# A router between attention and experts: residual and mean squares in quarters, logits in four column groups, picks taken from the routing table

### Which function is being tuned?

```python
D_MODEL = 1024; SEQ = 256; CTX_LEN = 256; DEPTH = 2
N_EXPERTS = 8; TOP_K = 2; D_FF = 2816; D_FF_EXPERT = 3584
...
def moe_swiglu(h, w_router, we_gate, we_up, we_down):
    t = h.reshape(-1, D_MODEL)
    logits = (t @ w_router).astype(jnp.float32)
    top_v, top_i = lax.top_k(logits, TOP_K)
    gates = jax.nn.softmax(top_v, axis=-1)
    comb = jnp.sum(jax.nn.one_hot(top_i, N_EXPERTS, dtype=jnp.float32) * gates[..., None], axis=1)
    out = jnp.zeros_like(t)
    for e in range(N_EXPERTS):
        out = out + comb[:, e:e + 1] * swiglu(t, we_gate[e], we_up[e], we_down[e])
    return out.reshape(shp)
...
# layer 1 (of 0 and 1), the latent stream of 256 tokens
h_lat = h_lat + m_lat[:, 2] * (neighbourhood_attention(...) @ w_out_na)
f_lat = modulate(rmsnorm(h_lat, g_ffn), m_lat[:, 3], m_lat[:, 4])
h_lat = h_lat + m_lat[:, 5] * moe_swiglu(f_lat, ...)
return rmsnorm(h_lat, g_final)
```

### What was edited?

The residual is added and its squares are summed by quarters (one token tile, one column half), the first half while the second half of the output projection still runs. The splits of the first two steps of expert 0 move into the same stretch. Each token tile gets its root and its normalised rows by itself, and ScalarE modulates half of the columns. The logits are made transposed, in eight products of 32 zero-padded router columns that lie in four column groups, copied out, and summed over the groups by a product with `foldE`. The two rank comparisons are made over both tiles at once and reduced together. The picks of job 0 read the routing table, ahead of the overflow table; the number of overflow jobs is read into registers later. GpSimd clears the accumulator instead of VectorE.

```diff
-        wr = sb("wr", [P, KD, NE])
+        wr = sb("wr", [P, KD, 32])
+        foldE = sb("foldE", [P, NE])
...
+                    sp.wait_ge(wr_zero, 1)
+                    sp.dma_start(wr[:, :, 0:NE], w_router[0].rearrange("(k p) e -> p k e", p=P)).then_inc(cst_land, 16)
...
+            pool.wait_ge(t_qk, C + AT)
+            pool.memset(acc[:, :, :], 0.0).then_inc(acc_zero, 1)
...
-            norm(NORM_FFN, 1, RES_ATT + 1)
             hi(gu1(0, 0))
+
+            def square_part(n, tt, nh):
+                act.wait_ge(r_res, C + n + 1)
+                cols_ = slice(nh * 512, nh * 512 + 512)
+                act.activation(xn[:, tt, cols_], h_all[:, 1, tt, cols_], ACT.Square,
+                               accum_out=st[:, 2 * nh + tt:2 * nh + tt + 1]).then_inc(r_ss, 1)
+
+            act.wait_ge(gu_used, C + gu1(9).n + 1)
+            square_part(0, 0, 0)
+            square_part(1, 1, 0)
+            hi_half(gu1(1, 0), 0, hi_gu[:, 1, :, :])
+            def root_part(tt):
+                act.wait_ge(r_ms, C + tt + 1)
+                act.activation(st[:, 6 + tt:7 + tt], st[:, 8 + tt:9 + tt], ACT.Sqrt).then_inc(r_sq, 1)
+
+            square_part(2, 0, 1)
+            root_part(0)
+            hi_half(gu1(1, 0), 1, hi_gu[:, 1, :, :])
+            square_part(3, 1, 1)
+            root_part(1)
+            for q in range(2, 4):
+                act.wait_ge(n_tr, C + 4 * NORM_FFN + q + 1)
+                for kk in range(2):
+                    kt = 2 * q + kk
+                    ins = act.activation(aT[:, kt, :], py[:, q, kk * T:kk * T + T], ACT.Identity,
+                                         bias=modT[:, 1, 3, kt, 1:2], scale=gsT[:, 1, 1, kt, 1:2])
+                ins.then_inc(r_a, 1)
+            act.wait_ge(r_lt, C + 1)
+            act.activation(hnat[:, 0, :], ptr[:, 0:T], ACT.Copy).then_inc(r_lc, 1)
             act.wait_ge(r_mx, C + 1)
             for tt in range(TT):
                 act.activation(small[:, 2 + tt, :], small[:, tt, :], ACT.Exp, bias=st[:, 10 + tt:11 + tt]).then_inc(r_ex, 1)
-            hi(gu1(1, 0))
             hi_down(d1(0, 0))
...
+            gathered(0)
             act.wait_ge(r_jobs, C + 1)
             over = act.value_load(jint[0:1, 3:4], min_val=0, max_val=OVER)
-            gathered(0)
...
+            dve.memset(wr[:, :, :], 0.0).then_inc(wr_zero, 1)
...
-            residual(RES_ATT, 1, done=(gu_used, C + GU_MOE))
-            norm(NORM_FFN, 1, 1, 1)
-            dve.memset(acc[:, :, :], 0.0)
+            def picks(j, first=False):
+
+                if not first:
+                    dve.wait_ge(j_gat, j * 2 + C)
+                    dve.wait_ge(j_bt, j + C)
+                col = (lambda a: route[:, a, 0:1]) if first else (lambda a: jobs[:, a, bass.ds(j, 1)])
+                for tt in range(TT):
+                    dve.tensor_scalar(pick[:, tt, :], iota, col(2 + tt), col(tt), ALU.is_equal, ALU.mult)
+                dve.drain()
+                for tt in range(TT):
+                    ins = dve.tensor_scalar(pickg[:, tt, :], pick[:, tt, :], col(4 + tt), None, ALU.mult)
+                ins.then_inc(j_pick, 1)
+
+            def res_part(tt, nh):
+                cols_ = slice(nh * 512, nh * 512 + 512)
+                dve.tensor_tensor(xn[:, tt, cols_], py[:, 2 * tt + nh, :], grow[:, cols_], ALU.mult)
+                dve.drain()
+                dve.tensor_tensor(h_all[:, 1, tt, cols_], h_all[:, 1, tt, cols_], xn[:, tt, cols_], ALU.add).then_inc(r_res, 1)
+
+            def mean_part(tt):
+                dve.wait_ge(r_ss, C + 3 + tt)
+                dve.scalar_tensor_tensor(out=st[:, 8 + tt:9 + tt], in0=st[:, 2 + tt:3 + tt], scalar=1.0 / D, in1=st[:, 4 + tt:5 + tt],
+                                         op0=ALU.mult, op1=ALU.add).then_inc(r_ms, 1)
+
+            def tile_rows(tt):
+                ms, y, t_ = st[:, 8 + tt:9 + tt], st[:, 6 + tt:7 + tt], st[:, 10 + tt:11 + tt]
+                dve.wait_ge(r_sq, C + tt + 1)
+                dve.reciprocal(y, y)
+                dve.drain()
+                dve.tensor_scalar(t_, y, y, ms, ALU.mult, ALU.mult)
+                dve.drain()
+                dve.tensor_scalar(t_, t_, -0.5, 1.5, ALU.mult, ALU.add)
+                dve.drain()
+                dve.tensor_tensor(y, y, t_, ALU.mult)
+                dve.drain()
+                dve.tensor_scalar(xn[:, tt, :], h_all[:, 1, tt, :], y, None, ALU.mult).then_inc(n_xn, 1)
+
+            dve.wait_ge(g_ev, RES_ATT + (C + 1))
+            dve.wait_ge(gu_used, C + GU_L1 + 11)
+            res_part(0, 0)
+            res_part(1, 0)
             lo(gu1(0, 0))
+            dve.wait_ge(y_tile, RES_ATT + (C + 1))
+            res_part(0, 1)
+            lo_half(gu1(1, 0), 0, (hi_gu[:, 1, :, :], lo_gu[:, 1, :, :]))
+            dve.wait_ge(r_ss, C + 2)
+            dve.tensor_scalar(st[:, 4:6], st[:, 0:2], 1.0 / D, EPS, ALU.mult, ALU.add)
+            dve.drain()
+            mean_part(0)
+            dve.wait_ge(gu_used, C + GU_MOE)
+            res_part(1, 1)
+            tile_rows(0)
+            mean_part(1)
+            tile_rows(1)
+            for q in range(2):
+                norm_mod(NORM_FFN, q, 1, 1, 1, py[:, q, :])
+            lo_half(gu1(1, 0), 1, (hi_gu[:, 1, :, :], lo_gu[:, 1, :, :]))
 
 
             dve.wait_ge(r_lg, C + 1)
             dve.tensor_copy(small[:, 0:2, :], pm[:, 0:2 * NE].rearrange("p (a e) -> p a e", a=TT))
             dve.drain()
+            four = [P, TT, NE, NE]
+            l_j, l_i = small[:, 0:2, None, :].to_broadcast(four), small[:, 0:2, :, None].to_broadcast(four)
+            equal = sg[:, 0, 0:P].rearrange("p (a e j) -> p a e j", a=TT, e=NE)
+            above = sg[:, 1, 0:P].rearrange("p (a e j) -> p a e j", a=TT, e=NE)
+            dve.tensor_tensor(equal, l_j, l_i, ALU.is_equal)
+            dve.tensor_tensor(above, l_j, l_i, ALU.is_gt)
             dve.tensor_reduce(st[:, 8:10], small[:, 0:2, :], AXX, ALU.max)
             dve.drain()
+            dve.tensor_tensor(equal, equal, low8[:, None, :, :].to_broadcast(four), ALU.mult)
             dve.tensor_scalar(st[:, 10:12], st[:, 8:10], -1.0, None, ALU.mult).then_inc(r_mx, 1)
-
-            cmp16 = sg[:, 0, 0:TT * NE * NE].rearrange("p (a e) -> p a e", e=NE)
-            for tt in range(TT):
-                l_ = small[:, tt, :]
-                dve.tensor_tensor(cmp16[:, tt * NE:tt * NE + NE, :], l_[:, None, :].to_broadcast([P, NE, NE]),
-                                  l_[:, :, None].to_broadcast([P, NE, NE]), ALU.is_equal)
             dve.drain()
-            for tt in range(TT):
-                dve.tensor_tensor(cmp16[:, tt * NE:tt * NE + NE, :], cmp16[:, tt * NE:tt * NE + NE, :], low8[:, :, :], ALU.mult)
+            dve.tensor_tensor(equal, equal, above, ALU.add)
             dve.drain()
-            rank = small[:, 4:8, :].rearrange("p a e -> p (a e)")
-            dve.tensor_reduce(rank[:, 0:TT * NE], cmp16, AXX, ALU.add)
-            dve.drain()
-            for tt in range(TT):
-                l_ = small[:, tt, :]
-                dve.tensor_tensor(cmp16[:, tt * NE:tt * NE + NE, :], l_[:, None, :].to_broadcast([P, NE, NE]),
-                                  l_[:, :, None].to_broadcast([P, NE, NE]), ALU.is_gt)
-            dve.drain()
-            dve.tensor_reduce(rank[:, TT * NE:2 * TT * NE], cmp16, AXX, ALU.add)
-            dve.drain()
-            dve.tensor_tensor(small[:, 4:6, :], small[:, 4:6, :], small[:, 6:8, :], ALU.add)
+            dve.tensor_reduce(small[:, 4:6, :].rearrange("p a e -> p (a e)"), sg[:, 0, 0:P].rearrange("p (n j) -> p n j", j=NE), AXX, ALU.add)
             dve.drain()
             dve.tensor_scalar(route[:, 0:TT, :], small[:, 4:6, :], TOPK - 0.5, None, ALU.is_lt)
...
+            picks(0, True)
...
-            dve.wait_ge(r_jobs, C + 1)
-            over = dve.value_load(jint[0:1, 3:4], min_val=0, max_val=OVER)
-
-            def picks(j, first=False):
-
-                if not first:
-                    dve.wait_ge(j_gat, j * 2 + C)
-                    dve.wait_ge(j_bt, j + C)
-                for tt in range(TT):
-                    dve.tensor_scalar(pick[:, tt, :], iota, jobs[:, 2 + tt, bass.ds(j, 1)],
-                                      jobs[:, tt, bass.ds(j, 1)], ALU.is_equal, ALU.mult)
-                dve.drain()
-                for tt in range(TT):
-                    ins = dve.tensor_scalar(pickg[:, tt, :], pick[:, tt, :], jobs[:, 4 + tt, bass.ds(j, 1)], None, ALU.mult)
-                ins.then_inc(j_pick, 1)
...
-            picks(0, True)
-            lo_half(gu1(1, 0), 0)
             gathered(0)
             gates_back(0)
-            lo_half(gu1(1, 0), 1)
             lo_down(d1(0, 0))
+            dve.wait_ge(r_jobs, C + 1)
+            over = dve.value_load(jint[0:1, 3:4], min_val=0, max_val=OVER)
+            dve.wait_ge(acc_zero, 1)
...
-            pe.wait_ge(n_a, C + 4 * (NORM_FFN + 1))
+            for kt in range(KD):
+                if kt % 2 == 0:
```

(31 more changed lines are left out.)

### Where does the old version spend its time?

The page is one execution under the profiler, slowest core; times in us unless marked ns, Lnnn a source line. Parts: engine busy times, 40 slices in busy tenths (PEclk is TensorE's granted clock), DMA queues, the critical chain, the costliest instruction groups (busy, mean ns, idle before and its releaser), DMA issues.

```text
span 2075.1 us, 28076 instructions
## 1 busy us (share of the span) xinstructions
PE 1966.8 (95%) x9754; PEld 1587.7 (77%) x9754; DVE 1457.5 (70%) x1443; ACT 1162.8 (56%) x1062; POOL 44.6 (2%) x45
## 2 busy tenths in 40 slices
PE   4999999999999989779999999999999999999995
PEld 2678777777888978667778788787877878788784
DVE  3453644354555456468898888988889888888885
ACT  3232434344334455247677676776767767677673
POOL 0000120000000012000000000000000000000000
PEclk7999999999999999779999999999999999999998
DMA  8652687867653542449999999999999999999992
GB/s 311 226 177 84 240 305 269 291 210 263 223 183 116 180 126 48 141 163 366 342 333 366 315 366 346 336 367 318 367 343 338 366 315 366 314 368 367 323 366 81
DMA packets 419995, 566.80 MB, mean 273 GB/s; under 512 B 33378, under 2 KB 337184, under 8 KB 419936
## 3 DMA queue, kind: packets, MB, share of 16 engines
q1 hardware_dynamic: 418720, 561.95, 79.8%
q0 software_dynamic: 1216, 4.02, 0.5%
HBM read 560.87 MB, written 5.04 MB: 273 GB/s over the span
## 4 chain that ended last, share of the span: by engine, by line
PE 89%; DVE 4%; DMA 2%; issue 2%; ACT 2%; DVEq 1%; SPq 1%; ACTq 0%
PE pg L1346 17%; PE pg L1348 17%; PE pg L1347 17%; PE py L1346 9%; PE py L1348 9%; PE py L1347 9%; PE turn_mix L1334 2%; PE py L1696 2%; PE turn_mix L1641 2%; PE py L1725 2%; PE turn_mix L1434 1%; DMA raw_gu<-in_w_mod_dram 1%; DVE lo_gu L818 1%; PE turn_mix L1341 1%; DMA raw_gu<-in_we_up_dram 1%
## 5 line engine op out<-in xcount | busy, mean ns | idle before, releaser
L818 DVE TENSOR_TENSOR lo_gu<-raw_gu,hi_gu 128x2048 fp32r<-128x2048 f32 x330 | 754.2, 2290 | 292.3 <-ACT hi_gu L509 288.0
L509 ACT ACTIVATE hi_gu<-raw_gu 128x2048 fp32r<-128x2048 f32 x330 | 629.0, 1911 | 134.6 <-DMA raw_gu<-in_w_ff_up_dram 75.5
L1346 PE MATMUL pg<-hi_gu,a_hi 128*128 128x512 f32 x1368 | 552.5, 404 | 7.1 <-DVE a_lo L868 2.9
L1348 PE MATMUL pg<-lo_gu,a_hi 128*128 128x512 f32 x1368 | 536.4, 392 | 0.0
L1347 PE MATMUL pg<-hi_gu,a_lo 128*128 128x512 f32 x1368 | 535.5, 391 | 0.0
L826 DVE TENSOR_TENSOR lo_d<-raw_d,hi_d 128x2048 fp32r<-128x2048 f32 x148 | 339.7, 2295 | 27.9 <-ACT hi_d L524 26.3
L524 ACT ACTIVATE hi_d<-raw_d 128x2048 fp32r<-128x2048 f32 x148 | 283.2, 1914 | 72.6 <-PE py L1348 72.1
L1346 PEld LDWEIGHTS pg<-hi_gu,a_hi 128*128 128x128 f32 x1368 | 258.1, 189 | 71.6 <-issue 19.2
L1348 PEld LDWEIGHTS pg<-lo_gu,a_hi 128*128 128x128 f32 x1368 | 257.9, 189 | 55.4
L1347 PEld LDWEIGHTS pg<-hi_gu,a_lo 128*128 128x128 f32 x1368 | 258.5, 189 | 51.2 <-issue 1.9
L1346 PE MATMUL py<-hi_d,hT 128*128 128x512 f32 x680 | 269.9, 397 | 12.6 <-DVE hT L932 12.6
(11 more groups left out here) (231 smaller groups left out, 1759.4 us busy)
## 6 DMA issues: line engine op xcount, KB each, us to landing
raw_gu<-in_we_gate_dram SPq DMA_DIRECT2D x252, 512.0 KB, 7.7
raw_gu<-in_we_up_dram SPq DMA_DIRECT2D x252, 512.0 KB, 8.8
raw_d<-in_we_down_dram SPq DMA_DIRECT2D x126, 1024.0 KB, 6.8
raw_gu<-in_w_mod_dram SPq DMA_DIRECT2D x96, 512.0 KB, 5.8
raw_gu<-in_w_ff_gate_dram SPq DMA_DIRECT2D x44, 512.0 KB, 7.6
raw_gu<-in_w_ff_up_dram SPq DMA_DIRECT2D x44, 512.0 KB, 8.8
raw_d<-in_w_ff_down_dram SPq DMA_DIRECT2D x22, 1024.0 KB, 10.4
raw_gu<-in_w_qkv_dram SPq DMA_DIRECT2D x40, 512.0 KB, 4.7
```

What stands on the lines that cost most here:

```text
L509: act.activation(dst[:, 4 * h:4 * h + 4, :], raw_gu[:, u.raw_slot, 4 * h:4 * h + 4, :], ACT.Copy).then_inc(gu_hi, 1)
L818: dve.tensor_tensor(lo_[:, k, :], raw_gu[:, u.raw_slot, k, :], hi_[:, k, :].bitcast(F32), ALU.subtract).then_inc(gu_lo, 1)
L1346: pe.matmul(dst, a[0], b[0], start=first, stop=False)
L1348: return pe.matmul(dst, a[0], b[1], start=False, stop=last)
```

### What were the times without the change?

| | |
|---|---|
| time, median of 3 runs (us) | 2075.23 (2073.48 to 2076.59) |
| the profiled execution: time / span (us) | 2076.89 / 2075.1 |
| TensorE busy | 1966.8 us (95%) |
| VectorE busy | 1457.5 us (70%) |
| ScalarE busy | 1162.8 us (56%) |
| DMA | 566.80 MB, mean 273 GB/s |
| chain that ended last, by engine | PE 89%, DVE 4%, DMA 2%, issue 2%, ACT 2% |
| granted TensorE clock, 866 to 892 us | 0.50 |
| granted TensorE clock, 892 to 910 us | 0.77 |
| granted TensorE clock, 950 to 2060 us | 1.00 |

### What was predicted before the run?

Bound, where the change acts, by a serial VectorE and TensorE chain from the output projection's end that leaves the weight queue still; 8 + 5.9 + 2.3 - 0.5 = 15.7 us less gives 2059.5 us, between 2055.5 and 2064.5.

### Did it help?

New time over old: 0.9905, so faster.

The kernel with the change takes 2055.04 us (median of 4 runs, 2053.41 to 2055.14) against 2075.41 us (2073.48 to 2076.59) for the kernel before: ratio 0.9905, 95% interval 0.9892 to 0.9917, so 20.4 us less. The profiled execution took 2053.41 us, the lowest of the four, with a span of 2051.6 us.

The account below looks back on a forecast made before the run.

Parts of the forecast that it names:

- projection's end to the reading of the logits: Output projection to logits: fewer transposes, shared modulation, wide products and a freer VectorE bring the reading 8 us sooner.
- reading to the gather: From reading the logits to the gather's start: merged comparisons and earlier picks save 5.9 us.
- gates to the queue: Ahead of the down weights' split: another split of 2.28 us is gone, so loads restart 2.3 us sooner.
- given back elsewhere: Register loads and a GpSimd clear beside attention may take back half a microsecond.
- Picks directly behind the positions: Positions to gather: with picks behind a copy of the positions, about 1.5 of 6.4 us is needed, 5 saved.
- merged comparisons: Reading of the logits to positions, 3.1 us before: merging the comparisons saves about 0.9 us.
- The step that was mis-sized: Ahead of the transposes: the turned rows wait for the second tile's norm, at about the same time as before.
- The rival that fell: Early splits delay quarters, ScalarE reloads tables on the chain, the later stage swallows gains: about 2080 us; chance of slower 0.02.

Follow-up runs that it names:

- the longer set of added products: The kernel before with 30, 12, 24 and 40 unread identity products in four TensorE gaps between projection and gather: 2073.33 us against 2073.96.
- the shorter set: The kernel before with 26, 12, 12 and 18 unread identity products in the same four TensorE gaps: 2070.52 us against 2074.78.

### Why was the prediction right in its direction and too small in its size?

Main cause, shown: the router's serial chain between the output projection and the restart of the weight queue got shorter by 22.2 us, from 55.35 to 33.19 us, and all that follows takes the same time (1162.5 to 1164.0 us from that restart to the end in all eight kernels profiled here). It had been forecast that what the chain gives up reaches the end in full, since TensorE is busy without a gap at 950 to 1000 us; that held to within 1.5 us. The largest parts are the logits read 11.7 us sooner and a gather that follows the positions after 1.51 us instead of 6.42.

The forecast was 2059.5 us (15.7 us less), between 2055.5 and 2064.5 us; the kernel took 2055.04 us, 20.4 us less, 0.5 us under the range. By terms, in the profiled executions:

| term | forecast, us | measured, us |
|---|---|---|
| projection's end to the reading of the logits | 8 | 11.7 (22.51 to 10.80) |
| reading to the gather | 5.9 | 6.0 (11.81 to 5.81) |
| gather to the gates | 0 | 2.25 (15.58 to 13.33) |
| gates to the queue | 2.3 | 2.2 (5.45 to 3.25) |
| given back elsewhere | -0.5 | -0.6 |

The measured terms add up to 21.5 us. By the medians it is 20.4 us; the profiled execution of the new kernel was the lowest of its four. That the last term came out as forecast is luck: the time behind the queue's restart scatters by 1.5 us over the eight kernels, and no run shows what register loads or the clear on GpSimd cost.

**The steps that held.** Picks directly behind the positions, merged comparisons, and the last split out of the queue's way came to 8.2 us as forecast. Inside this sum the gather's start behind the positions gave 4.9 us, the comparisons 0.75 (3.09 to 2.34 us from the reading to the positions; 0.9 was forecast), the split 2.2, and 0.3 came from the positions' own products (2.30 to 1.96 us), which had not been counted. With that split put back alone, 2.2 us came back between gates and queue (5.46 instead of 3.25 us) and the kernel took 2058.36 us. But the 5 us of the picks aren't a property of the picks: put alone into the kernel before, they bring the gather forward by 4.9 us and the queue by only 2.6 us. Of the difference 1.1 us is lost ahead of the first products, where VectorE has the overflow table and a split to finish before the gathered columns, and 1.1 us in these products, more of which ran at half clock.

**The step that was mis-sized.** The forecast had the second tile's normalised rows "at about the same time as before". They came 5.57 us after the projection, and 8.13 us in the kernel with whole tiles put back: with quarters only the last quarter's sum, and the root and inverse of one tile, stand behind the projection. The forecast put these 2.6 us at nothing. With whole tiles the logits are read at 14.56 instead of 10.80 us and the kernel takes 2058.79 us; the other part of this difference is mainly the transposes (16 behind the rows and not 8, about 1.4 us), which the forecast had counted. So it is in part chance that 14.56 lies close to the 14.7 us of the forecast (872 less 857.27). The form of the logits is a larger part: with the small products put back alone the reading came 5.5 us later and the kernel took 2059.00 us. In the kernel before it was hidden, since VectorE came for the logits 0.7 us after they were done; it took the removal of the clear and the splits from VectorE to make it count. At half clock the small products (16 in the code, 32 in the trace) took 6.97 us, and the 8 wide ones (16 in the trace) 2.29 us; at full clock it was 3.87 against about 2.0 us. The Trainium skill, TensorEngine Tiling (Array Packing), Performance Considerations, has for a right-hand operand of 32 free columns the swap of the two operands with 4x column tiling. The trace agrees in direction, with a factor of 3.0 at half clock and 2.0 at full, and with the copy and the sum over groups still to pay.

One piece was overlooked in the diff: the kernel before also split the normalised columns into `a_hi` and `a_lo`, which the experts don't read, since they split the gathered ones. The change drops that. These splits took 2.8 us of VectorE, among the modulations and behind them; two of the four (at 868.90 and 870.40 us) kept the last modulated columns back, by about 1.2 us as an estimate from the starts of the modulations around them. No run put them back alone; undoing the logits' form (5.5 us) and the quarters (3.8 us) leaves 2.4 of the 11.7 us, if the parts simply add, for them, for the shared modulation and for VectorE being free.

**The term that was missing: TensorE's clock.** In the kernel before it fell to half at 859 to 860 us, while TensorE idled for 7.4 us behind the projection, and stood there until nearly 897 us. In the kernel after the same gap was 3.48 us; the clock fell in it too, but was at full again from 862 to 868 us. The kernel before with otherwise useless products in TensorE's gaps took 2070.52 us instead of 2074.78, and the same gather and first products took 11.52 instead of 15.58 us. In the kernel after they took 13.33 us. How much of this the change earns is open: with the one split put back, which leaves TensorE's program alone, the same stretch took 15.68 us, with whole tiles 15.56, and with the old logits 13.12. So shorter gaps give the clock a chance to be up, and the execution decides; the profiled one took 1.7 us less than the median of the other three. The 2.25 us of the table may be its luck in good part. The Trainium skill, TensorE: Matmul & The Clock Gate, What's actually happening, says that the default state is throttled and that activity releases the throttle. The filled gaps agree (1.00 at 855 to 873 us with 26 added products behind the projection and 12 behind the transposes, where the kernel before had 0.50 from 861 us on), though not everywhere, as the last section tells.

**The rival that fell.** The strongest way to a slower kernel was that early splits delay the quarters, that table loads of ScalarE fall on the chain, and that transfers at 366 GB/s swallow the gain. The table load ahead of the roots ran at 853.89 us, under the projection; the first quarters were added before the first split began, and the third waited for it until 851.67 us, later than its own columns but still 3.6 us ahead of the projection's end. ScalarE began the squares of the last quarter 0.6 us late, behind a half split (857.58 us, the quarter was added at 857.00), but had them before VectorE asked for them at 858.63 us. The transfers swallow nothing, as the constant time behind the queue's restart shows.

### What carries over to other kernels?

When a stage that runs at the limit follows a serial stretch, find the event that restarts its supply (here the issue of one load) and count every part of the stretch up to it; a run whose time from that event to the end is constant shows that the count is complete. Undo parts in the new kernel rather than add them to the old one: what is hidden behind another engine in the old (the logits behind VectorE, the picks' gain in part behind a split) gets its true price only there. And look at the granted clock of a stretch full of waits before pricing its products by rows at full speed or at half; count milestones from the start of the stretch, so that differences of clock elsewhere stay out.

### What did the hardware show that was not expected?

TensorE's clock fell although TensorE was busy. With the longer set of added products the windows show TensorE busy 6.00 of 6.00 us at 873 to 879 us and the granted clock at 0.53. It fell at the end of the logits' products of 8 columns each (32 in the trace, 4.10 us at 868.60), which followed a gap of 1.67 us: 0.91 at 871 to 872 us, 0.50 behind. Right after that stretch, with identity products still going on, it was 1.00 (879 to 885 us). With the shorter set it fell in the same place, at 873 us, again behind those products and a gap of 1.67 us, and was at full again within 876 to 877 us. Whether the few columns or the gap brought it down was not tried.

Executions differ in where the projection ends: by 2.4 us over the four kernels whose code is that of the kernel before up to there (854.89 to 857.27 us), and by 2.1 us over the other four (854.05 to 856.14 us). The granted clock at 30 to 52 us, in code common to all eight, was 0.50 in one and 0.64 to 0.78 in the others. That is as large as some of the effects studied here, and it is why the run with the picks alone could be judged by its trace and not by its time.
